# State-space layer: the fourth-power readout table moves to POOL and ScalarE, the skip term into PSUM, and the scan runs in three pieces

**Profiler page.** One profiled execution on the slowest core, in us unless ns is written; L12 is line 12 of the kernel. 1 busy time (PEld: TensorE's weight loads), 2 busy tenths in 40 slices (PEclk: granted clock), 3 DMA queues, 4 the chain that ended last, 5 costly groups with the idle time before them and its releaser, 6 DMA issues.

```text
span 2822.0 us, 54038 instructions
## 1 busy us (share of the span) xinstructions
PE 2746.6 (97%) x19945; PEld 2704.6 (96%) x19945; DVE 1596.4 (57%) x2637; ACT 1165.8 (41%) x1508; POOL 382.6 (14%) x527
## 2 busy tenths in 40 slices
PE   8999999999999999999999997999999999999997
PEld 7999999899999999999999996999999999999996
DVE  7656665556554455655555557565554555455554
ACT  5544444334333333435554333544433344334432
POOL 1333333221000000060001450110000000000011
PEclk9999999999999999999999999999999999999998
DMA  6444444446545554445544531445555554555543
GB/s 176 125 128 122 129 137 122 124 141 159 141 140 141 146 146 141 132 137 144 140 136 134 144 92 35 126 138 147 147 148 148 149 149 141 144 155 148 145 139 93
DMA packets 739214, 382.97 MB, mean 136 GB/s; under 512 B 13561, under 2 KB 734757, under 8 KB 739141
## 3 DMA queue, kind: packets, MB, share of 16 engines
q1 hardware_dynamic: 722352, 365.34, 45.7%
q10 hardware_dynamic: 14228, 9.31, 1.1%
q0 software_dynamic: 2560, 7.29, 1.0%
HBM read 373.31 MB, written 8.57 MB: 135 GB/s over the span
## 4 chain that ended last, share of the span: by engine, by line
PE 86%; DVE 6%; issue 3%; ACT 3%; POOL 1%; ACTq 1%; DMA 0%; DVEq 0%; SPq 0%; POOLq 0%
PE banks L1540 28%; PE banks L1541 27%; PE banks L1542 27%; ACT wh L484 1%; DVE wl L991 1%; DVE SB L1210 1%; PE banks L1679 1%; PE banks L1687 1%; PE banks L1605 0%; DVE X L1227 0%; DVE CT L1157 0%; PE banks L1685 0%; POOL BX L408 0%; DVE m L1424 0%; DVE m L1422 0%
## 5 line engine op out<-in xcount | busy, mean ns | idle before, releaser
L991 DVE TENSOR_TENSOR wl<-raw,wh 128x1024 fp32r<-128x1024 f32 x708 | 895.2, 1265 | 931.0 <-ACT wh L484 930.3
L1540 PE MATMUL banks<-h,wh 128*128 128x336 f32 (+1 forms) x3648 | 1163.7, 319 | 9.2 <-DVE h L1001 3.6
L1541 PE MATMUL banks<-h,wh 128*128 128x336 f32 (+1 forms) x3648 | 1151.5, 316 | 0.0
L1542 PE MATMUL banks<-h,wl 128*128 128x336 f32 (+1 forms) x3648 | 1149.3, 315 | 0.0
L484 ACT ACTIVATE wh<-raw 128x1024 fp32r<-128x1024 f32 x708 | 748.7, 1058 | 950.0 <-PE banks L1542 936.5
L1540 PEld LDWEIGHTS banks<-h,wh 128*128 128x128 f32 x3648 | 688.8, 189 | 13.9 <-DVE h L1001 4.1
L1541 PEld LDWEIGHTS banks<-h,wh 128*128 128x128 f32 x3648 | 688.2, 189 | 3.3 <-issue 1.7
L1542 PEld LDWEIGHTS banks<-h,wl 128*128 128x128 f32 x3648 | 687.9, 189 | 0.0
L1540 PE MATMUL banks<-act,wh 128*128 128x336 f32 (+1 forms) x1888 | 599.2, 317 | 12.0 <-DVE GA L1091 3.2
L1541 PE MATMUL banks<-act,wh 128*128 128x336 f32 (+1 forms) x1888 | 595.5, 315 | 0.0
L1542 PE MATMUL banks<-act,wl 128*128 128x336 f32 (+1 forms) x1888 | 593.7, 314 | 0.0
(11 more groups left out here) (357 smaller groups left out, 1735.6 us busy)
## 6 DMA issues: line engine op xcount, KB each, us to landing
raw<-in_w_up SPq DMA_DIRECT2D x172, 512.0 KB, 4.0
raw<-in_w_gate SPq DMA_DIRECT2D x172, 512.0 KB, 3.9
raw<-in_w_down SPq DMA_DIRECT2D x160, 448.0 KB, 3.8
raw<-in_w_in_e SPq DMA_DIRECT2D x96, 512.0 KB, 3.8
raw<-in_w_out_e SPq DMA_DIRECT2D x32, 512.0 KB, 4.1
raw<-in_w_down SPq DMA_DIRECT2D x32, 512.0 KB, 4.1
raw<-in_w_in_c SPq DMA_DIRECT2D x16, 512.0 KB, 3.7
raw<-in_w_glu_v SPq DMA_DIRECT2D x16, 512.0 KB, 4.1
```

The source lines that it names most:

```text
L991: v.tensor_tensor(wl[:, j % RING, :], raw[:, j % RING, :], wh[:, j % RING, :].bitcast(F32), ALU.subtract) \
L1540: pe.matmul(out, whi, hi, start=first and k == 0, stop=False)
L1541: pe.matmul(out, whi, lo, start=False, stop=False)
L1542: ins = pe.matmul(out, wlo, hi, start=False, stop=last and k == kn - 1)
```

**Timings so far.**

- median of 3 runs: 2833.07 us (2826.51 to 2834.26)
- profiled execution: 2823.75 us, span 2822.0 us, mean granted TensorE clock 0.986
- TensorE (PE) busy: 2746.6 us, 97%
- VectorE (DVE) busy: 1596.4 us, 57%
- ScalarE (ACT) busy: 1165.8 us, 41%
- GpSimd (POOL) busy: 382.6 us, 14%
- chain that ended last: PE 86%, DVE 6%, issue 3%, ACT 3%, POOL 1%

**Reference program.**

```python
xr = einsum('btgc,gpc->btgp', u, bb_re)      # inputs of the states, and xi with bb_im
xi = einsum('btgc,gpc->btgp', u, bb_im)
xr[:, 0] += ar * s0r - ai * s0i              # state that comes in
xi[:, 0] += ar * s0i + ai * s0r
sr, si = complex_scan(ar, ai, xr, xi)        # s[t] = a * s[t-1] + x[t], complex
y = (einsum('btgp,gcp->btgc', sr, c_re) - einsum('btgp,gcp->btgc', si, c_im)
     + d_skip * u)
```

**Change tried.** POOL now makes the sum `C4` without zeros between the blocks (`[P, 2, 32, 16]`), right after its last input table and before `CT3`, and the skip tile `skip5`. ScalarE spreads `C4` into the blocks of `CT4` after its eight copies of `x5`. VectorE adds the skip term to the first tap of the convolution where that lies in PSUM, during tile (3, 2) of the projection, and ScalarE's copy takes it into `K5`. The last two scan quarters become one half. Buffers and semaphores follow.

```diff
-        m0, m1 = union(0, ("m0", [P, 2, QUARTER * BLK]), ("m1", [P, 2, QUARTER * BLK]))
+        m0, m1 = union(0, ("m0", [P, 2, 2 * QUARTER * BLK]), ("m1", [P, 2, 2 * QUARTER * BLK]))
...
 # ScalarE
-            e.wait_ge(bx_used, STEP)
+            e.wait_ge(k_made, 1)
+            e.wait_ge(c4_made, 1)
             for g in range(2):
                 ins = sc.activation(K5.rearrange("p k j n -> p (k j) n")[:, :, g * C5:(g + 1) * C5],
                                     bank[6].rearrange("p (m c) -> p m c", c=C5), ACT.Copy, scale=masks[:, g:g + 1])
             ins.then_inc(k_spread, 1)
             for j in range(8):
                 e.wait_ge(x5, j + 1)
                 take_x(lambda to, x: sc.activation(to, x, ACT.Copy), j).then_inc(x5a, 1)
+            e.wait_ge(ct4_zero, 1)
+            for g in range(2):
+                rowsl = slice(g * P5, (g + 1) * P5)
+                for r in range(2):
+                    ins = sc.activation(CT4[rowsl, :, r, :].rearrange("p j (q g c) -> p j q g c", q=4, g=2)[:, :, :, g, :],
+                                        C4[rowsl, r].rearrange("p (j q) c -> p j q c", q=4), ACT.Copy)
+            ins.then_inc(ct4_made, 1)
...
 # POOL, after the last input table, before CT3
+            for r in range(2):
+                times_power(gp, st, C0, 3, r, C4[:, r], bq[:], OF_C)
+                st.then(gp.tensor_tensor(C4[:, r], C4[:, r], bq[:], ALU.add))
+            gp.tensor_tensor(skip5[:], eye5[:].unsqueeze(1).to_broadcast([P, 8, C5]),
+                             prm[:, COL["d_skip"]:COL["d_skip"] + 8].unsqueeze(2).to_broadcast([P, 8, C5]), ALU.mult).then_inc(skip_made, 1)
+            gp.memset(sq[:, 0:1], 0.0).then_inc(c4_made, 1)
+            e.wait_ge(c4_made, 1)
             e.wait_ge(bx_used, STEP)
             e.wait_ge(ms_done, 3)
...
 # VectorE, in the projection
+                    if (i, j) == (3, 2):
+                        e.wait_ge(bx_used, STEP)
+                        e.wait_ge(skip_made, 1)
+                        first = bank[6][:, 0:8 * C5].rearrange("p (j c) -> p j c", c=C5)
+                        v.tensor_tensor(first, first, skip5[:], ALU.add).then_inc(k_made, 1)
...
 # VectorE, after the projection
-            e.wait_ge(ap_made, 1)
-            for r in range(2):
-                times_power(v, st, C0, 3, r, cpq[:, r, 0], cpq[:, r, 1], OF_C)
-            e.wait_ge(ct4_zero, 1)
-            for r in range(2):
-                ins = into_blocks(v, cpq[:, r, 0], cpq[:, r, 1], CT4[:, :, r, :])
-            ins.then_inc(ct4_made, 1)
-            e.wait_ge(k_spread, 1)
-            for j in range(8):
-                ins = v.scalar_tensor_tensor(out=K5[:, 0, j, :], in0=eye5[:], scalar=col("d_skip", j), in1=K5[:, 0, j, :],
-                                             op0=ALU.mult, op1=ALU.add)
-            ins.then_inc(k_made, 1)
-            e.wait_ge(ct4_made, 1)
             e.wait_ge(st_in, 1)
...
-            def scan_quarter(u):
+            def scan_pairs(u0, u1):
-                q = slice(u * QUARTER, (u + 1) * QUARTER)
-                e.wait_ge(x5a, 2 * u + 2)
+                q = slice(u0 * QUARTER, u1 * QUARTER)
+                nq = (u1 - u0) * QUARTER
+                e.wait_ge(x5a, 2 * u1)
...
-            for u in range(4):
-                scan_quarter(u)
+            scan_pairs(0, 1)
+            scan_pairs(1, 2)
+            scan_pairs(2, 4)
...
 # TensorE, before the convolution
-            e.wait_ge(k_made, 1)
             e.wait_ge(x5a, 8)
```

More of the change, by code:

```diff
@@ L237, in build @@
                                   ("fin5", [P, 1 + NS, 2, PAIRS]))
-        cpq, = union(at_h + 4 * (2 * PAIRS * XW + 16 * P), ("cpq", [P, 2, 2, PAIRS, C5]))
         io5o, = union(4 * 16 * P * STEP, ("io5o", [2 * PAIRS, 9, P]))
@@ L247, in build @@
             at_f, ("CT1", [P, 8, 2, P]), ("CT2", [P, 8, 2, P]), ("C0", [P, 2, PAIRS, C5]), ("B2", [P, 2, PAIRS, C5]),
-            ("AP5", [P, 3, len(POWERS), PAIRS]), ("eye5", [P, 2 * C5]))
+            ("AP5", [P, 3, len(POWERS), PAIRS]), ("eye5", [P, C5]))
+        C4, = union(at_f + 4 * (16 * P * 2 + 2 * PAIRS * C5), ("C4", [P, 2, PAIRS, C5]))
+        skip5, = union(at_u + 4 * (8 * STEP * XW + STEP * 8 * 2 * C5), ("skip5", [P, 8, C5]))
         tw5, = union(at_u + 11424, ("tw5", [P, 2, PAIRS]))
@@ L303, in build @@
         a_made, b2_made, cx_made, c0_made, ap_made, ct_made = (sem(n) for n in ("a_made", "b2_made", "cx_made", "c0_made", "ap_made", "ct_made"))
-        ct4_zero, ct4_made = sem("ct4_zero"), sem("ct4_made")
+        ct4_zero, ct4_made, c4_made, skip_made = sem("ct4_zero"), sem("ct4_made"), sem("c4_made"), sem("skip_made")
         u5_zero, bx_made, bx_used, bt_t, bt_c, k_spread, k_made = (
@@ L1311, in poles @@
                                                   masks[:, 2 * r + g:2 * r + g + 1], None, ALU.mult)
-                    v.tensor_reduce(eye5[:], ident[:].rearrange("p (q c) -> p c q", q=4), mybir.AxisListType.X, ALU.add) \
+                    v.tensor_reduce(eye5[:], ident[:].rearrange("p (q c) -> p c q", q=8), mybir.AxisListType.X, ALU.add) \
                         .then_inc(cx_made, 1)
@@ L1432, in scan_quarter @@
                     prev, cur = (xs[:, :, q, BLK * k:BLK * k + n] for k in (i - 1, i))
-                    A0 = AP5[:, 1:2, 3, q].unsqueeze(3).to_broadcast([P, 2, QUARTER, n])
-                    A1 = AP5[:, 0::2, 3, q].unsqueeze(3).to_broadcast([P, 2, QUARTER, n])
-                    m = lambda t: t[:, :, 0:QUARTER * n].rearrange("p r (q c) -> p r q c", c=n)
+                    A0 = AP5[:, 1:2, 3, q].unsqueeze(3).to_broadcast([P, 2, nq, n])
+                    A1 = AP5[:, 0::2, 3, q].unsqueeze(3).to_broadcast([P, 2, nq, n])
+                    m = lambda t: t[:, :, 0:nq * n].rearrange("p r (q c) -> p r q c", c=n)
                     complex_step(m(m0), m(m1), A0, A1, prev)
@@ L1440, in scan_quarter @@
                         v.tensor_tensor(SC[:, :, :, q].rearrange("p c r q -> p r q c"), cur[:, :, :, 0:PCH], m(m0)[:, :, :, 0:PCH], ALU.add)
-                        v.tensor_tensor(cur[:, :, :, PCH:n], cur[:, :, :, PCH:n], m(m0)[:, :, :, PCH:n], ALU.add).then_inc(scan5, 1)
-                        e.wait_ge(scan5, u + 1)
-            for u in range(4):
-                scan_quarter(u)
+                        v.tensor_tensor(cur[:, :, :, PCH:n], cur[:, :, :, PCH:n], m(m0)[:, :, :, PCH:n], ALU.add).then_inc(scan5, u1 - u0)
+                        e.wait_ge(scan5, u1)
+            scan_pairs(0, 1)
+            scan_pairs(1, 2)
+            scan_pairs(2, 4)
             e.wait_ge(x5, 8)
```

**Outcome.** New time over old: 0.9971, so close to no change.

The changed kernel takes 2819.66 us (median of 12 runs, 2810.03 to 2824.07); the kernel before, in 12 runs, 2826.45 us (2821.54 to 2834.26). The ratio is 0.9971, with a 95% interval of 0.9962 to 0.9980: about 8 us less (6 to 11 us); the two medians themselves differ by 6.79 us. The forecast shift was 5.3 us; the forecast time, 2828 us with a range of 2820 to 2834, lies too high.

What follows compares the result with a forecast made beforehand. The prediction took VectorE's chain in the state-space stage as the bound. An earlier scan start (3.2 us) and the joined half (2.1 us) sum to 5.3 us, giving 2828 us, range 2820 to 2834.

Steps and rivals of the forecast that it cites:

- the first term: State-space stage, scan start: 3.2 us gained by starting at about 1682.0, or 2 us if POOL is slow.
- The main cause: State-space stage: the change takes building the fourth-power table and adding the skip term out of VectorE's way before the scan.
- The sum: Whole kernel: 3.2 us from the earlier scan start plus 2.1 us from the joined half, 5.3 us or 0.19%.
- What bounds the stage: State-space stage: the critical chain runs on VectorE, not on TensorE.
- The scan starts when the second chunk lies copied, 3.2 us earlier: Scan start: set by ScalarE's copies of the second chunk, at about 1682.0; 2 us earlier if POOL is slow.
- POOL runs into the gap's end or up to 4 us past it: POOL's idle gap of 8.83 us: table work takes 6.4 to 12.2 us; state copy ends by about 1683.
- the feared slide of 12 us: Slower case: skip tile delays a VectorE split TensorE awaits; projection and all behind slide some 12 us, giving 2843 us.
- Thirteen operations fewer save about 2.1 us: Scan's last two quarters joined into one half: fewer operations, about 0.16 us fixed cost each, save about 2.1 us.
- The rest moves up whole: Behind the scan: carry, spread, readout and gelu follow unchanged and move up by the whole gain.
- the starting value: Whole kernel: the time before the change, 2833.07 us, from which the 5.3 us were taken to predict 2828 us.

**Why the prediction had the cause right, the first term too small and the time too high.**

**The main cause.** The kernel became faster because VectorE no longer builds the fourth-power table and adds the skip term between POOL's copy of the incoming state and the scan. In the trace before, 5.97 us lay there: POOL clearing the table 1.75, VectorE building it 2.8, the skip term 1.3, and short issues. With the work moved but the scan still in four quarters, the stretch from the first matmul of the input projection to the first of the glu product fell from 68.27 to 63.16 us, and the kernel's time stood at 0.9973 of before (0.9960 to 0.9987). With the joined half of the scan alone, and the work left on VectorE, the stretch was 67.74 us and the ratio 0.9999 (0.9986 to 1.0012). Which part of the gain is the table's and which the skip term's was not tried.

**The sum.** Forecast: 3.2 us from the earlier start and 2.1 from the joined half, 5.3 in all. Measured in the stretch: 5.39 from the start, 1.96 from the joined half, and 0.64 given back behind the scan, which is 6.71 us or 0.24%. The runs of the whole kernel say 0.29% (0.20 to 0.38), and their medians 0.24%. The first term made the sum too small; the rest came out a little below the forecast.

**What bounds the stage: right, in the traces.** The forecast had VectorE's chain, not TensorE, setting the end. Holding POOL's state copy back by 5.0 us, with eight needless products ahead of it, made the scan 5.01 us later and the stretch 4.66 us longer in its profiled execution. The whole time did not follow: that kernel's median was 2819.33 us, the same as with the scan in four quarters and no delay. Why it did not stays open; runs of either kernel spread by 9 to 11 us.

**"The scan starts when the second chunk lies copied, 3.2 us earlier": the step that failed in the sum.** The scan started 5.39 us earlier, and with POOL's copy of the incoming state, not with the chunk (ScalarE's copies of the second eighth of the projected inputs). The forecast took the chunk's arrival from the trace before, 8.06 us into the stretch. But TensorE was granted 0.51 of its clock in the first 7 us there, the level of 1.2 GHz, and 1.00, or 2.4 GHz, in the changed kernel's trace, where the chunk was copied at 4.81 us. TensorE had done the same ahead of both: dense matmuls at a granted clock of 1.00, then 2.45 us idle. Before, the slow chunk cost nothing, as VectorE came free only at 11.27 us; as a forecast of the next limit its row was 3.25 us too late. At full clock the limit is the state copy, which ended at 5.85 us. With that copy put earlier the scan began 4.90 us in, with the chunk. At half clock the chunk would hold the scan to about 8 us, an estimate from the executions with half clock, where its copy ended at 7.85 to 8.06 us; no run here had the changed order with half clock and the state copy on time. What decides between the two clocks, and how often either is granted, stays open, so the mean gain over many executions may lie between the two sums.

**"POOL runs into the gap's end or up to 4 us past it": right in kind, and mostly harmless.** POOL was to build the fourth-power table without its zeros, and the skip tile, in an idle gap. They took 10.1 us in a gap of 8.83. Counted from the first matmul of the input projection, the third-power table started 1.43 us later, POOL made up 0.9 of it, and the state copy ended 0.55 us later. The skip addition took 0.28 us and held up no weight split, so the feared slide of 12 us, a figure for which the forecast named no row, did not come: from POOL's last input table to that first matmul it was 18.82 us before and 18.80 after. POOL and VectorE did slow each other, and in these rows the one that began later grew. The same POOL sum took 2.15 us from 1668.49, inside a split of VectorE's (a weight's remainder), and 1.29 us from 1664.11, just ahead of one; that split then took 2.23 us, where one with POOL idle took 1.23 us in the trace before. The Trainium skill says in "SBUF — State Buffer", "Who interferes with whom", that a VectorE instruction with two SBUF inputs contends with a GpSimd one that reads SBUF. The trace agrees: the sum of 2.15 us lies beside a split, an instruction with two such inputs, that runs from 1667.93 to 1669.50.

**"Thirteen operations fewer save about 2.1 us": right.** Two scan quarters run as one half saved 1.96 us of the scan, and 1.98 with that change alone. Operations of 400 elements took 0.57 and of 800 took 0.99 us, which is 1.05 ns an element and 0.15 us fixed. The Trainium skill tells of such a fixed cost in "VectorE: DVE Perf Modes", "The TRN2 errata — SBUF-src ops pay a fixed extra latency per instruction"; the trace agrees. Joined without the moved work, most of the 2 us was lost, as POOL's copy came 1.2 us later in that execution and the scan with it.

**"The rest moves up whole": nearly.** TensorE's first readout of the spread states came 7.36 us earlier in the stretch, the glu product 6.71. Between them TensorE's own issue gaps were larger, with 0.97 and 0.81 us as the two longest after, where before the longest was 0.36 us. What makes them was not tried.

**The time itself: the starting value failed.** 2828 was the median of three runs, 2833.07, less the sum. Nine runs more took that median to 2826.45 us, 6.6 lower, and the measured 2819.66 came to lie 0.34 us under the range. Of the 8.1 us between 2827.8 and 2819.66 the starting value makes 6.6 and the sum, too small, 1.5. The kernel before spreads over 2821.54 to 2834.26 us, and a range of 2820 to 2834 around one median left too little for that.

**What to carry to other kernels.**

When work is taken off a chain, the next limit is a row that cost nothing before, so read under which clock it was taken and what it would be at the other level. List all the waits of the freed instruction: here it was POOL's state copy, not the chunk, that came last. And for a gain of some tenths of a per cent, measure between two marks inside the stage: whole profiled spans (2822.0 and 2821.8 us) hid all 6.7 us. Start the forecast of a time from more than three runs: this kernel's runs spread over 12.7 us, and the median of its first three lay 6.6 us above that of twelve.

**What had not been expected of the hardware.**

TensorE's clock at the start of the projection differed between executions with the same work ahead of it. In the timelines of all six kernels TensorE had been idle for 2.45 us before it; three executions (the kernel before, the joined half alone, the later state copy) were then granted 0.51 to 0.54 of the clock over 7 us, and the others the whole of it. The first two chunks were copied after 8 us in the one case and after 5 us in the other. This does not follow the change: the kernel with the later state copy, which differs from the changed one only in POOL's work, had the low clock.
